# Transposed quarters and sums of a Strassen product: what is transposed, and which engine forms the sums

### Which function is being tuned?

```python
def encoder_forward(x, norm_mix, w_in, pool_maps, ..., w_out, norm_ffn, w_ffn_gate, w_ffn_up, w_ffn_down, norm_final):
    h = rmsnorm(x, norm_mix[l])
    ...
    x = x + (g_a * a + g_b * b) @ w_out[l]
    h = rmsnorm(x, norm_ffn[l])
    x = x + (jax.nn.silu(h @ w_ffn_gate[l]) * (h @ w_ffn_up[l])) @ w_ffn_down[l]
    return rmsnorm(x, norm_final)
```

### What does the change do?

Only the second norm changes. TensorE transposes the four quarters A21, A22, A11, A12 of each pair (16 groups of four blocks in place of 28). ScalarE rounds the three pure quarters from PSUM and copies A21 from PSUM to a new buffer. VectorE forms the four sums from the transposed quarters (PSUM and the A21 copy) and makes the low parts of the pure quarters. ScalarE rounds the sums, and GpSimd, which no longer forms sums from the rows, writes their low parts (`sum_low`). The orders of all engines around the out projection and the first gate products are changed accordingly. The first norm keeps its scheme.

```diff
@@ -134,12 +134,24 @@
 
 FIRST_VISITS = ((0, (0, 1)), (1, (0, 1)), (0, (2,)), (1, (2,)))
 
-N2_AFTER = {8 + v: [v - 1] for v in range(1, 8)}
-N2_AFTER.update({17: [7, 8], 18: [9, 10], 19: [11, 12], 20: [13, 14]})
-
-N2_LAST = {(t, 21 + v): [15 + 3 * n + v] for n, t in enumerate(OUT_ROUNDS[-1][0]) for v in range(3)}
-N2_DONE = 21
-TR_BANK = [4 + f % 4 for f in range(28)] + [6 + f % 2 for f in range(7)] + [4 + f % 4 for f in range(21)]
+FILLS = [(p, i) for p in range(4) for i in range(4)]
+N2_AFTER = {9: [0], 10: [1], 12: [2], 13: [3], 17: [4], 18: [5], 19: [6], 20: [7]}
+N2_LAST = {(t, 21 + v): [8 + 3 * n + v] if 3 * n + v < 4 else [] for n, t in enumerate(OUT_ROUNDS[-1][0]) for v in range(3)}
+N2_DONE = 12
+TR_BANK = [4 + f % 4 for f in range(28)]
+
+
+PURE = ("A11", "A12", "A22")
+PURE_COUNT = {("A11", 0): 4, ("A12", 0): 5, ("A22", 0): 6}
+PURE_COUNT.update({(part, p): 6 + 3 * (p - 1) + i + 1 for p in range(1, 4) for i, part in enumerate(PURE)})
+SUM_PARTS = ("S2", "S3", "S1", "S4")
+SUM_COUNT = {(part, p): 4 * p + i + 1 for p in range(4) for i, part in enumerate(SUM_PARTS)}
+MADE = ("S1", "S2", "S3", "S4")
+MADE_COUNT = {(part, p): (4 if p == 0 else 4 + 4 * p) + i + 1 for p in range(4) for i, part in enumerate(MADE)}
+HI2 = {}
+for _p in range(4):
+    for _part in (PURE * 2 if _p == 0 else ("A22", "A11", "A12")) + SUM_PARTS:
+        HI2.setdefault((_part, _p), []).append(sum(len(v) for v in HI2.values()) + 1)
 
 ALL_BANKS = 21
...
+        def quarter_at(p, part, j):
+
+            if p:
+                i = ("A21", "A22", "A11", "A12").index(part)
+                return ps[:, 4 + i, :].rearrange("p (k c) -> p k c", c=P), slice(0, 4), 4 * p + i + 1
+            c = 256 * (part[2] == "2")
+            b = 7 if part[1] == "2" else 6
+            return (ps[:, b, c:c + 256].rearrange("p (k c) -> p k c", c=P), slice(2 * j, 2 * j + 2),
+                    2 * j + (1 if b == 7 else 2))
 
         x_t = x.rearrange("s (t p) d -> s t p d", p=P)
...
+            def sum_low(s, p, parts=SUM_PARTS):
+
+                for part in parts:
+                    n = PARTS.index(part)
+                    pool.wait_ge(hi2_ready, due("hi2_ready", s, HI2[part, p][-1]))
+                    nc.gpsimd.tensor_tensor(S[:, p, n, 1, :, :], mixed2[p][MADE.index(part)][:, :, :],
+                                            S[:, p, n, 0, :, :].bitcast(F32), ALU.subtract).then_inc(low_ready, 1)
+
...
@@ -1042,32 +1072,32 @@
                     leading_lows(s, 0, (1,))
                     third_pair_sum(s, 0)
                     leading_lows(s, 0, (2, 3))
-                    mix_first(s, 0, 3)
-                    mix_last(s, 0, 3)
+                    mix_first(s, 3)
+                    mix_last(s, 3)
                 for n in range(FF0):
                     pair_parts(s, n)
                 for j in range(TT):
                     up_low(s, j)
                 for op in range(9):
                     out_low(s, op)
-                mix_first(s, 1, 0)
-                out_low(s, 9)
-                mix_last(s, 1, 0)
-                for op in range(10, 14):
+                for op in range(9, 12):
                     out_low(s, op)
-                mix_first(s, 1, 1)
+                sum_low(s, 0, SUM_PARTS[:2])
+                out_low(s, 12)
+                sum_low(s, 0, SUM_PARTS[2:])
+                out_low(s, 13)
                 out_low(s, 14)
-                mix_last(s, 1, 1)
                 out_low(s, 15)
-                mix_first(s, 1, 2)
-                mix_last(s, 1, 2)
+                sum_low(s, 1)
                 first_pair_sum(s, FF0)
                 leading_lows(s, FF0, (0,))
                 second_pair_sum(s, FF0)
+                leading_lows(s, FF0, (1,))
+                sum_low(s, 2, SUM_PARTS[:1])
                 third_pair_sum(s, FF0)
-                leading_lows(s, FF0, (1, 2, 3))
-                mix_first(s, 1, 3)
-                mix_last(s, 1, 3)
+                leading_lows(s, FF0, (2, 3))
+                sum_low(s, 2, SUM_PARTS[1:])
+                sum_low(s, 3)
                 for n in range(FF0, N_PAIRS):
                     pair_parts(s, n)
...
+            def quarter_fills(s, fs):
+
+                for f in fs:
+                    p, i = FILLS[f]
+                    low, high = xn2[p][:, 0, :], xn2[p][:, 1, :]
+                    pe.wait_ge(xn_ready, due("xn_ready", s, 8 + 2 * p + 2))
+                    if p == 0:
+
+                        b, k0 = 7 - i % 2, 2 * (i // 2)
+                        tiles = [(high if b == 7 else low)[:, (4 * c + k) * P:(4 * c + k + 1) * P]
+                                 for c in range(2) for k in range(k0, k0 + 2)]
+                        reader = ("pure_ready", s, 3 * (i // 2) + 3)
+                    else:
+                        b = 4 + i
+                        tiles = [(high, high, low, low)[i][:, (4 * (i % 2) + k) * P:(4 * (i % 2) + k + 1) * P] for k in range(4)]
+                        reader = (("a21_ready", s, 2 + p), ("pure_ready", s, PURE_COUNT["A22", p]),
+                                  ("pure_ready", s, PURE_COUNT["A11", p]), ("pure_ready", s, PURE_COUNT["A12", p]))[i]
+                    bank_read(b)
+                    for c, tile in enumerate(tiles):
+                        ins = nc.tensor.transpose(ps[:, b, c * P:(c + 1) * P], tile, ident_sb[:, :])
+                    ins.then_inc(fill_full, 1)
+                    last[b] = reader
+
+            def parts_ready(s, n, part, pairs):
+
+                if n == 0:
+                    pe.wait_ge(s_ready, due("s_ready", s, 7 * (pairs - 1) + TR_ORDER.index(part) + 1))
+                elif part in PURE:
+                    pe.wait_ge(pure_ready, due("pure_ready", s, PURE_COUNT[part, pairs - 1]))
+                else:
+                    pe.wait_ge(low_ready, due("low_ready", s, SUM_COUNT[part, pairs - 1]))
 
...
             def ff_products(s):
 
                 leading_product(s, FF0, 0)
-                part_transposes(s, 1, (21, 22))
+                quarter_fills(s, (12, 13))
                 leading_product(s, FF0, 1)
+                quarter_fills(s, (14, 15))
+                leading_product(s, FF0, 3)
                 leading_rest(s, FF0, 0)
-                part_transposes(s, 1, (23,))
-                leading_product(s, FF0, 3)
-                part_transposes(s, 1, (24, 25))
                 pair_product(s, 7 * FF0 + 2, done=0)
-                part_transposes(s, 1, (26, 27))
                 leading_rest(s, FF0, 1, done=2)
                 leading_rest(s, FF0, 3)
 
...
@@ -1431,11 +1491,11 @@
                     out_products(s, visit, tiles)
                 for visit in range(2, len(VISITS) - 3):
                     out_products(s, visit, OUT_ROUNDS[visit // 8][0])
-                    part_transposes(s, 1, N2_AFTER.get(visit, ()))
+                    quarter_fills(s, N2_AFTER.get(visit, ()))
                 for t in OUT_ROUNDS[-1][0]:
                     for visit in range(len(VISITS) - 3, len(VISITS)):
                         out_products(s, visit, (t,))
-                        part_transposes(s, 1, N2_LAST[t, visit])
+                        quarter_fills(s, N2_LAST[t, visit])
                 ff_products(s)
                 for n in range(FF0, N_PAIRS):
...
+            def quarter_his(s, p, j=0, parts=PURE):
+
+                for part in parts:
+                    quarter, ks, n = quarter_at(p, part, j)
+                    act.wait_ge(fill_full, due("fill_full", s, n))
+                    if p == 2 and part == "A22":
+                        act.wait_ge(low_ready, due("low_ready", s, SUM_COUNT["S4", 1]))
+                    if p == 3 and part == "A12":
+                        act.wait_ge(low_ready, due("low_ready", s, SUM_COUNT["S4", 2]))
+                    nc.scalar.copy(S[:, p, PARTS.index(part), 0, ks, :], quarter).then_inc(hi2_ready, 1)
+
+            def copy_a21(s, p, j=0):
+
+                quarter, ks, n = quarter_at(p, "A21", j)
+                act.wait_ge(fill_full, due("fill_full", s, n))
+                if p > 1:
+                    act.wait_ge(sum_made, due("sum_made", s, MADE_COUNT["S3", p - 2]))
+                nc.scalar.copy(a21[p % 2][:, ks, :], quarter).then_inc(a21_ready, 1)
+
+            def sum_his(s, p, parts=SUM_PARTS):
+
+                for part in parts:
+                    act.wait_ge(sum_made, due("sum_made", s, MADE_COUNT[part, p]))
+                    nc.scalar.copy(S[:, p, PARTS.index(part), 0, :, :], mixed2[p][MADE.index(part)][:, :, :]
+                                   ).then_inc(hi2_ready, 1)
...
@@ -1828,28 +1913,47 @@
                 second_stats(s, 1)
                 out_hi(s, 8)
                 second_stats(s, 2)
-                for v in range(4):
-                    part_his(s, 1, [v])
-                    out_hi(s, 9 + v)
-                part_his(s, 1, range(4, 7))
+                copy_a21(s, 0, 0)
+                quarter_his(s, 0, 0)
+                out_hi(s, 9)
```

(149 more changed lines are left out.)

101 lines of the change are left out of this document (48 added, 53 removed).

### What does the profiler show before the change?

The page is one execution under the profiler, slowest core; times in us unless marked ns, Lnnn a source line. Parts: engine busy times, 40 slices in busy tenths (PEclk is TensorE's granted clock), DMA queues, the critical chain, the costliest instruction groups (busy, mean ns, idle before and its releaser), DMA issues. The chain is left out here.

```text
span 2569.0 us, 33173 instructions
## 1 busy us (share of the span) xinstructions
PE 2516.7 (98%) x12020; PEld 2069.0 (81%) x12020; DVE 1281.4 (50%) x1745; ACT 1033.2 (40%) x1984; POOL 1733.7 (67%) x1286
## 2 busy tenths in 40 slices
PE   6999999999999999999989999999999999999998
PEld 5788778788788888888778887778878888888887
DVE  6762556654422222378877435656453222223868
ACT  5234554444433333345552345534444233233445
POOL 7666446645889888756567754564468888887543
PEclk8999999999999999999999999999999999999999
DMA  3444455462333333364443535555623333334644
GB/s 132 160 138 144 151 161 173 164 239 75 90 93 121 99 101 109 117 229 154 143 159 111 153 103 161 161 174 177 216 84 93 99 106 103 103 107 154 199 122 145
DMA packets 329025, 354.68 MB, mean 138 GB/s; under 512 B 30368, under 2 KB 236064, under 8 KB 327328
## 3 DMA queue, kind: packets, MB, share of 16 engines
q1 hardware_dynamic: 327136, 348.25, 42.8%
q10 hardware_dynamic: 1728, 4.30, 0.5%
HBM read 251.11 MB, written 101.38 MB: 137 GB/s over the span
## 5 line engine op out<-in xcount | busy, mean ns | idle before, releaser
L1109 PE MATMUL ps<-S,t_hi 128*128 128x512 f32 (+2 forms) x2336 | 916.5, 392 | 10.5 <-POOL t_lo L889 5.5
L1111 PE MATMUL ps<-S,t_lo 128*128 128x512 f32 (+2 forms) x2336 | 904.1, 387 | 0.0
L1110 PE MATMUL ps<-S,t_hi 128*128 128x512 f32 (+2 forms) x2336 | 903.3, 387 | 0.0
L1109 PEld LDWEIGHTS ps<-S,t_hi 128*128 128x128 f32 x2336 | 439.1, 188 | 107.1 <-issue 11.5
L1111 PEld LDWEIGHTS ps<-S,t_lo 128*128 128x128 f32 x2336 | 439.0, 188 | 89.6
L1110 PEld LDWEIGHTS ps<-S,t_hi 128*128 128x128 f32 x2336 | 439.5, 188 | 85.8 <-issue 1.0
L889 POOL TENSOR_TENSOR t_lo<-wraw,t_hi 128x512 fp32r<-128x512 f32 x185 | 246.3, 1332 | 204.9 <-ACT t_hi L1533 201.7
L889 POOL TENSOR_TENSOR t_lo<-wraw_ff,t_hi 128x512 fp32r<-128x512 f32 x225 | 294.9, 1312 | 88.4 <-ACT t_hi L1533 84.4
L889 POOL TENSOR_TENSOR t_lo<-R,t_hi 128x512 fp32r<-128x512 f32 x154 | 220.1, 1434 | 181.4 <-ACT t_hi L1533 181.4
L1533 ACT CAST t_hi<-wraw_ff 128x512 fp32r<-128x512 f32 x225 | 139.6, 623 | 366.4 <-PE ps L1111 366.2
L1109 PE MATMUL ps<-t_hi,d_hi 128*128 128x512 f32 x616 | 241.0, 391 | 1.7 <-POOL t_lo L889 1.7
(11 more groups left out here) (165 smaller groups left out, 3969.9 us busy)
## 6 DMA issues: line engine op xcount, KB each, us to landing
d_raw<-d_rows SPq DMA_DIRECT2D x154, 256.0 KB, 3.2
d_rows<-act_f SPq DMA_DIRECT2D x110, 256.0 KB, 2.2
wraw_ff<-w_ffn_up SPq DMA_DIRECT2D x44, 512.0 KB, 4.7
R<-w_ffn_down SPq DMA_DIRECT2D x88, 256.0 KB, 3.3
wraw<-w_in SPq DMA_DIRECT2D x42, 512.0 KB, 5.6
sp_rows<-gst SPq DMA_DIRECT2D x80, 256.0 KB, 2.4
wraw_ff<-w_ffn_gate SPq DMA_DIRECT2D x40, 512.0 KB, 5.1
wo_raw<-w_out SPq DMA_DIRECT2D x36, 512.0 KB, 3.3
```

The source lines that it names most:

```text
L1109: nc.tensor.matmul(o_ps, w[0], r[0], start=begins, stop=False, skip_group_check=True)
L1110: nc.tensor.matmul(o_ps, w[0], r[1], start=False, stop=False, skip_group_check=True)
L1111: return nc.tensor.matmul(o_ps, w[1], r[0], start=False, stop=ends, skip_group_check=True)
```

### How fast was the old version?

| | before |
|---|---|
| median of 3 launches | 2571.65 us (2570.87 to 2571.69) |
| the profiled launch's own time | 2570.83 us |
| its span in the profile | 2569.0 us |
| TensorE matmul busy | 2516.7 us, 98% |
| GpSimd busy | 1733.7 us, 67% |
| VectorE busy | 1281.4 us, 50% |
| ScalarE busy | 1033.2 us, 40% |
| granted TensorE clock, mean | 0.997 of full |

### What did the forecast say?

TensorE bounds the kernel and also waits for feeding engines. Saving 8.4 us of transposes plus perhaps a microsecond or two, mostly lost at the gate-product handover, leaves 2 to 3 us: 2568.5 us, range 2560 to 2577.

### What happened to the run time?

The kernel now needs 0.99% more time.

| | before | after |
|---|---|---|
| median | 2571.67 us (2570.87 to 2574.38, 4 launches) | 2597.12 us (2596.75 to 2598.57, 4 launches) |
| ratio to before | | 1.0099, 95% interval 1.0087 to 1.0111 |
| span in the profile | 2569.0 us | 2596.8 us |
| TensorE matmul instructions, busy | 12020, 2516.7 us | 11924, 2523.4 us |
| granted TensorE clock, mean | 0.997 | 0.988 |

The kernel became 25.5 us slower.

A forecast was written before the change was run, and what follows sets the result against it.

The forecast's parts named there:

- TensorE bounds the kernel, and also waits for the engines that feed it: Where the change acts, in the second norm, TensorE was taken as the bound and as waiting for its feeding engines; no size.
- A group of four transposes holds TensorE 0.35 us, so 12 groups fewer per input save 8.4 us in all: Second norm's transposes: 12 of 28 groups removed per input save 4.2 us each input, if nothing else ends later.
- Less waiting for sums made from rows may add a microsecond or two before the last tiles: Second norm before the last tiles: TensorE waits less for sums made from rows, perhaps a microsecond or two saved.
- the sum: The prediction's total over its terms for the second norm and the handover: about 2 to 3 us saved.
- The first weight part can start a little earlier, about 651.5 us: Handover to gate products: GpSimd's first low weight part starts at about 651.5 us, in place of 653.61 us.
- GpSimd has 15 operations instead of 11 up to the fifth product, about 21 us, so that most of the gain is lost there: Handover to gate products: 15 GpSimd operations need at least 19.4, about 21 us, leaving about 1 us per input, not 4 to 6.
- the predicted 672.5 to 673 us: Start of the fifth gate product in the first input, claimed about 1 us earlier per input than before.
- TensorE's wait for both last normed tiles lies beside GpSimd's chain and is not added: Before TensorE's next transposes: a new wait for both last normed tiles, running beside GpSimd's chain, counted as no added time.
- Strongest way to slower: GpSimd's operations stretch: Handover: GpSimd operations stretch to 2.13 us while VectorE makes sums; chain grows some 4 us per input, time near 2578 us.

### Why was the prediction wrong?

The 25.5 us have two causes. The larger is the order in which ScalarE and VectorE take their work in the middle of the second norm: at two places TensorE waited over 4 us for it, each time followed by a stretch at half the clock. With the arithmetic and all instructions kept and only the order at these two places changed, the kernel took 2579.64 us in place of 2597.12 us, 17.5 us less. The smaller is GpSimd's work at the handover to the gate products, where the change puts four more operations in front of the fifth product's weights: from the first low weight part to the fifth product's, GpSimd takes 24.2 us in that kernel, 20.2 us before the change, 4.0 us per input or about 8 of the remaining 7 to 9 us. The first cause is shown by runs, the second is read from the timelines; no run shortened GpSimd's chain alone. Moving the residual and statistics of the last two tiles forward as well let that chain start earlier, and the kernel took 2571.17 us, level with the kernel before (ratio 0.9999, 0.9989 to 1.0009). Whether the same move would have sped up the kernel before is not known.

Single waits and starting times below are of the first input. The fifth gate product is the point to which the prediction counted; the change started it 13.1 us later, counted from the first transposed group of the stage.

**TensorE bounds the kernel, and also waits for the engines that feed it.** Right, and it should have been carried through to the middle of the stage. I priced only the handover at its end.

**A group of four transposes holds TensorE 0.35 us, so 12 groups fewer per input save 8.4 us in all.** Right in kind, somewhat large in size. When the first 12 groups per input of the kernel with both orders mended were issued twice, and nothing else changed, it took 7.4 us more by the medians and 4.9 us by the ratios to the kernel before, 0.20 to 0.31 us a group.

**Less waiting for sums made from rows may add a microsecond or two before the last tiles.** This step failed, with the wrong sign. I looked at the waits that the change takes away, not at those that the new order of each engine makes. ScalarE rounded the next out weights only after the fourth transposed group, so that TensorE waited 4.39 us for weights that had long been loaded (with the order mended they were rounded from 608 us on, in place of 615 us). VectorE made the second pair's low parts only after two rows of out weights, so that TensorE waited 4.37 us for a PSUM bank. Per input, TensorE's idle time in the stage rose from 5.1 to 15.6 us. With the first of the two orders mended alone the kernel took 2585.76 us, 11.4 us less; with the second alone 2595.64 us, which is no clear gain; with both 2579.64 us.

**What the sum had no term for: the clock.** Behind each wait of 2.96 us or more in the changed kernel TensorE ran at the 1.2 GHz level for some microseconds: the granted clock was 0.52 in 618 to 624 us and 0.50 in 652 to 656 us, and 512-column matmuls started every 0.43 us in place of 0.23. So a wait of 4.39 us cost 4.39 + 2.4 us, and its removal moved the fifth gate product by 7.1 us. The kernel before had no wait in this stage over 1.45 us and held a clock of 1.00 there. By the Trainium skill ("TensorE: Matmul & The Clock Gate", "What's actually happening") the low clock is TensorE's default and activity releases it; the trace agrees, as the spacing of the matmuls went back from 0.43 to 0.23 us at 623.88 us, while they ran on.

**The first weight part can start a little earlier, about 651.5 us.** This step failed too: GpSimd began it at 662.93 us in the changed kernel. Nine to ten of these 11.4 us are the two waits above and the low clock behind them, as with both orders mended GpSimd began it at 652.96 us. The rest is a chain that I had seen but priced too short: third pair's sums, residual and statistics of tile 6, rounding of the weights. It starts behind four low parts of GpSimd (6.00 us), because they read the memory that the third pair's parts overwrite. TensorE, which has fewer transposes, was there earlier and waited 5.87 us for this part. With the residual and statistics taken ahead of the third pair, the wait was 0.62 us, GpSimd began at 647.43 us, and the kernel was 8.5 us faster.

**GpSimd has 15 operations instead of 11 up to the fifth product, about 21 us, so that most of the gain is lost there.** Right in mechanism, too small in size, and this step failed by that. The count left out one of the two ends: it was 12 operations before and is 16 after. And the operations before the change had taken 20.2 us, waits and all, so that four more at 1.29 us give about 25 us and not 21. Measured from the start of the first part to the end of the fifth product's it was 24.35 us in the changed kernel, 24.2 us with both orders mended, and 25.8 us with all three, of which 4.7 us were waiting. So the chain alone took 4.0 to 5.6 us per input, about all that the removed transposes save (at most 4.2 us) or more. That the fifth product then began at 673.27 us with all three orders mended, near the predicted 672.5 to 673 us, is luck: the chain started 4 us earlier than predicted and was 5 us longer.

**TensorE's wait for both last normed tiles lies beside GpSimd's chain and is not added.** In the changed kernel it was 1.97 us, also followed by a lowered clock (0.63 in 672 to 676 us). In the kernel with all three orders mended it was 4.49 us, followed by a clock of 0.50 in 656 to 661 us. In both the fifth product still waited for GpSimd's part (0.78 and 0.63 us). Whether the wait lengthens GpSimd's chain, which needs the last pair's transposes, stays open.

**Strongest way to slower: GpSimd's operations stretch.** Hardly. Over the seven low parts of sums in 674.64 to 684.70 us of the changed kernel one took 1.26 us, as short as any before. The four of the second pair took 5.95 us while VectorE was at work, 1.49 us each, and a few single operations took 2.1 to 2.3 us, as before. The slower side came from waits that I had not listed.

### What carries over to other kernels?

When a change moves operations between engines, go through each engine's new order for the operation that waits longest, and ask what ready work for the bottleneck stands behind it; here roundings of 1.05 us each behind a transposed group cost 11.4 us over two inputs. Price a wait of the matmul engine with the slow stretch after it. Price a longer chain by the time that the old one took, waits included, plus the operations added, and not by operations alone. And expect one mended wait to come back at the next place: mending the second wait alone gave 1.5 us, with the first mended it gave 6.1 us (4.1 us by the ratios), and the third change of order was then worth another 8.5 us.

### What did the runs show of the hardware?

In the second norm of these launches every wait of TensorE of 2.96 us or more (up to 7.10 us) was followed by a stretch at the 1.2 GHz level, at once or within 1.1 us, and waits of 1.34 to 1.46 us with no long wait shortly before them were followed by none. Where the end of such a stretch can be seen, it lasted 2.6 to 5.3 us, so the same wait does not always cost the same. Nor does the length of a wait settle it: in the kernel with only the second pair's sums earlier a wait of 0.98 us in the first input (until 684.37 us) was followed by 3.2 us at the low level, and one of 0.96 us at the same place of the second input by none. TensorE's weight loads slow down with the clock, from 0.19 to 0.33 us each.

A two-input operation on 128x512 values mostly took GpSimd 1.26 to 1.3 us and VectorE 0.68 us. The Trainium skill ("GPSIMD Engine Reference", "Engine selection") calls GpSimd about twice as slow for these; the traces agree, with 1.9. So moving 16 low parts per input from VectorE to GpSimd, in exchange for 16 sums, left both engines' busy totals as they were (VectorE 1281.4 and 1283.2 us, GpSimd 1733.7 and 1727.6 us), but put GpSimd's share later, onto the chain of the handover.
